# Two transformer blocks in float32: the moving rows of the matmuls put at other addresses

## The chip, the core and the metric

The kernel runs on one core of a Trainium2 chip. The metric is the time of one execution on the device in microseconds (us), as the median of several runs; beside it stands one execution taken by the hardware profiler, which gives the trace. The engines are TensorE (PE; its loads of the stationary operand are listed apart as PEld), VectorE (DVE), ScalarE (ACT), GpSimd (POOL) and SyncE (SP), which issues the loads of the weights.

## The reference

One sequence of 256 tokens with 1024 channels goes through two blocks, each of two layers. In short form:

```python
def first_block(h):                       # 2 layers
    h = h + 0.5 * swiglu(rmsnorm(h), w_gu, w_down)          # 1024 -> 2 x 2816 -> 1024
    u = rmsnorm(h) @ w_in                                   # conv, latent attention, two gates
    h = h + (sigmoid(g_conv) * y_conv + sigmoid(g_mla) * y_mla) @ w_o
    h = h + 0.5 * swiglu(rmsnorm(h), w_gu, w_down)
    h = h + sigmoid(rmsnorm(h) @ w_ple_gate) * (p @ w_ple_proj)

def second_block(h):                      # 2 layers
    u = rmsnorm(h) @ w_in_2               # sparse attention, convolution, pooling
    h = h + rmsnorm(mix @ w_out_2)
    h = h + rmsnorm(square(relu(rmsnorm(h) @ w_up_2)) @ w_down_2)   # 1024 -> 4096 -> 1024
    h = h + sigmoid(h @ ple_gate_2) * (p @ ple_proj_2)
```

All is float32. Nearly all the work is products of the 256 tokens with weight matrices.

## The kernel before

**Tiling.** Activations lie transposed: 128 channels across the partitions, 256 tokens along each. A tensor of 1024 channels is KD = 8 such rows of 256 numbers, 1024 bytes in each partition. Weights come in chunks of 128 x 2048 numbers by DMA into `raw` (3 buffers); ScalarE rounds them into a high part `w_hi` (L800), VectorE puts the rest into a low part `w_lo` (L1313), both in rings of 4 chunks of 8192 bytes. Activations are split in the same way into `xh` and `xl` (the normed input), `hh` and `hl` (the hidden values of a feed-forward step), `gh` and `gl` (the input of the last gate) and a number of smaller pairs.

**Matmuls.** `product` (L2025 to L2032) makes one 128 x 256 tile of a product from pairs: for each row k of the input it issues three matmuls, L2028 (high weights, high row), L2029 (high weights, low row), L2030 (low weights, high row). The weights are the stationary operand, the row of activations is the moving one, so each matmul reads 256 moving numbers per partition while the 128 columns of the next stationary operand are loaded. `project` and `halves` (L2048, L2058) go through all 8 rows for one half of a unit, then again for the other half: 48 matmuls a chunk. `pair` (L2070) takes two chunks together and goes row by row, so that each row is used in four triples, twelve matmuls, before the next. `accumulate` (L2122) multiplies the hidden rows into the banks of `acc`: for each of 8 output tiles two rows, 48 matmuls a step; `hidden(p)` (L2135) gives rows 2p and 2p + 1 in even and odd steps. A gated feed-forward has 11 steps, and there are four of them; the MLP of the second block has 16 steps and there are two. In the second block some products take tokens as the stationary operand (`token_half`, L2367): there `xh` and `xl` are loaded as weights and the weights move.

**Order.** TensorE's order is written out by hand, the two blocks in turn; the other engines follow by semaphores. Nothing in the order around the change depends on addresses.

**Memory.** Tensors lie one behind the other in each partition in the order of their declarations (L307 to L330), each at the next multiple of 32 bytes: `raw`, `w_hi`, `w_lo`, `h`, `xh`, `xl`, then the constants and small ones, `ka`, `kb`, `vp`, `pw`, the float32 arena `fa` and the arena `ra` of split values. `cut` (L332) makes a view into an arena at an offset counted in numbers of 4 bytes. `xh`, `xl`, `hh`, `hl`, `gh` and `gl` have rows of ROW = 260 numbers, 1040 bytes, of which 256 are used (L59, L311, L312, L352, L382). All other split rows in `ra` follow each other without a gap, 1024 bytes apart: the latents (L370), the merged branches `mh` and `ml` (L380), which `w_o` multiplies, and others.

Of the kernel before, what the change touches and what calls it, by code (L numbers as in the profile page):

```python
# [34 lines left out]
F32R = mybir.dt.float32r  # L35
# [5 lines left out]
P = 128  # L41
T = 256
TB = T // P
D = 1024
KD = D // P
# [10 lines left out]
CH = 2048  # L56
WORK = 4

ROW = T + 4  # L59
EPS = 1e-6  # L60
LN_EPS = 1e-5
NEG = -1e30
# [235 lines left out]
def build(nc, ins, out):  # L298
    with ExitStack() as ctx:
        def sb(name, shape, dt=F32):  # L300
            return ctx.enter_context(nc.sbuf_tensor(name, shape, dt))
# [6 lines left out]
        w_hi = sb("w_hi", [P, RING, CH], F32R)  # L308
        w_lo = sb("w_lo", [P, RING, CH], F32R)
        h = sb("h", [P, KD, T])  # L310
        xh = sb("xh", [P, KD, ROW], F32R)[:, :, 0:T]  # L311
        xl = sb("xl", [P, KD, ROW], F32R)[:, :, 0:T]  # L312
        consts = sb("consts", [P, C_KEPT])
        rot_r = sb("rot_r", [P, 2, P], F32R)
        zero_r = sb("zero_r", [P, P], F32R)
# [14 lines left out]
        ra = sb("ra", [P, 10240], F32R)  # L330

        def cut(arena, at, *dims):  # L332
            n = 1
            for d in dims:
                n *= d
            v = arena[:, at:at + n]
            if len(dims) == 2:
                v = v.rearrange("p (a b) -> p a b", a=dims[0])
            if len(dims) == 3:
                v = v.rearrange("p (a b c) -> p a b c", a=dims[0], b=dims[1])  # L340
            return v

        ident = consts[:, C_ID:C_ID + P]
        ones = consts[:, C_ONES:C_ONES + P]
        mask1 = consts[:, C_MASK:C_MASK + 384]
# [3 lines left out]
        lneps_col = consts[:, C_COL + 3:C_COL + 4]  # L349

        gs, si, us, hid = (cut(fa, i * 1024, 2, 2, T) for i in range(4))
        hh, hl = (cut(ra, i * 4 * ROW, 2, 2, ROW)[:, :, :, 0:T] for i in range(2))  # L352
        sq = cut(fa, 4096, KD, T)

        lat = cut(fa, 0, 6, T)
# [23 lines left out]
        krph, krpl = ra[:, 7680:7936], ra[:, 7936:8192]  # L379
        mh, ml = cut(ra, 0, KD, T), cut(ra, 2048, KD, T)  # L380

        gh, gl = (cut(ra, 4 * ROW * 4 + i * KD * ROW, KD, ROW)[:, :, 0:T] for i in range(2))  # L382

        pp = cut(fa, 0, KD, T)
        gate = cut(fa, 2048, 4, 2, T)
# [2276 lines left out]
```

## Time and profile before

| what | value |
|---|---|
| median of 3 runs | 1977.84 us (1977.26 to 1979.76) |
| the profiled execution, first to last instruction | 1978.2 us |
| TensorE busy | 1935.2 us (98%), 16060 matmuls |
| VectorE busy | 1350.9 us (68%) |
| ScalarE busy | 996.9 us (50%) |
| GpSimd busy | 237.4 us (12%) |
| mean granted clock of TensorE | 0.994 of full speed |
| DMA | 329.57 MB, 167 GB/s in the mean |

A matmul's row in the trace covers about 0.28 us, though the next begins some 0.12 us later: matmuls overlap, and their ends are modelled. What a matmul costs is therefore read from the distance between starts, or from the number of matmuls in a window of known length.

### The profile page before, as it was taken

How to read it: one execution, taken by the hardware profiler on the slowest of the kernel's cores; microseconds unless marked ns; L12 is line 12 of the kernel's file. 1: busy time of each engine (PE TensorE's matmuls, PEld its weight loads, DVE VectorE, ACT ScalarE, POOL GpSimd, SP SyncE). 2: the span in 40 equal slices, each digit the busy share in tenths (PEclk: the TensorE clock that was granted, in tenths of full speed). 3: DMA queues.
4: the chain of work that ended last, by engine and by line, in shares of the span. 5: the costliest groups of instructions: out<-in, count | busy, mean ns of one | idle time of the engine just before them, and what ended most of it. 6: DMA issues, size and time to landing. Idle time of an engine off the chain costs nothing.

```text
span 1978.2 us, 36952 instructions
## 1 busy us (share of the span) xinstructions
PE 1935.2 (98%) x16060; PEld 1916.9 (97%) x16060; DVE 1350.9 (68%) x1608; ACT 996.9 (50%) x1233; POOL 237.4 (12%) x168
## 2 busy tenths in 40 slices
PE   8999999999999999999999999998999999899999
PEld 8999999999999999999999999898999999799998
DVE  6655777775559655687785557896855589676556
ACT  5443545563437444545554445776533466654443
POOL 3000100010002000100010001473100016710000
PEclk9999999999999999999999999999999999899999
DMA  8555454465554655544556554424555543237551
GB/s 278 199 180 182 144 174 160 133 211 192 192 183 156 213 182 183 183 137 143 171 171 213 185 181 152 158 67 132 170 187 187 166 152 113 70 112 231 191 183 53
DMA packets 246533, 329.57 MB, mean 167 GB/s; under 512 B 6246, under 2 KB 218788, under 8 KB 246372
## 3 DMA queue, kind: packets, MB, share of 16 engines
q1 hardware_dynamic: 246018, 326.79, 50.0%
q8 instruction: 127, 2.08, 0.4%
q0 software_dynamic: 96, 0.26, 0.1%
q10 hardware_dynamic: 258, 0.16, 0.0%
q14 instruction: 34, 0.28, 0.0%
HBM read 326.14 MB, written 1.05 MB: 165 GB/s over the span
## 4 chain that ended last, share of the span: by engine, by line
PE 79%; DVE 12%; POOL 3%; ACT 3%; DMA 1%; issue 1%; SPq 0%; POOLq 0%; DVEq 0%; ACTq 0%
PE work L2028 17%; PE work L2029 17%; PE work L2030 17%; PE acc L2028 9%; PE acc L2030 9%; PE acc L2029 9%; DVE w_lo L1313 4%; POOL fa L747 2%; ACT w_hi L800 1%; DVE ra L1326 1%; DMA raw<-in_w_in_dram 1%; DVE xl L1347 1%; DVE fa L1358 1%; POOL fa L741 1%; PE acc L2105 1%
## 5 line engine op out<-in xcount | busy, mean ns | idle before, releaser
L1313 DVE TENSOR_TENSOR w_lo<-raw,w_hi 128x2048 fp32r<-128x2048 f32 (+2 forms) x313 | 709.8, 2271 | 107.8 <-ACT w_hi L800 105.8
L2028 PE MATMUL work<-xh,w_hi 128*128 128x256 f32 x2560 | 721.8, 282 | 9.6 <-DVE w_lo L1313 6.1
L2029 PE MATMUL work<-xl,w_hi 128*128 128x256 f32 x2560 | 718.6, 281 | 0.0
L2030 PE MATMUL work<-xh,w_lo 128*128 128x256 f32 x2560 | 717.0, 280 | 0.0
L800 ACT ACTIVATE w_hi<-raw 128x2048 fp32r<-128x2048 f32 (+2 forms) x313 | 576.6, 1849 | 165.4 <-PE work L2030 74.6
L2028 PEld LDWEIGHTS work<-xh,w_hi 128*128 128x128 f32 x2560 | 482.3, 188 | 13.9 <-issue 8.0
L2029 PEld LDWEIGHTS work<-xl,w_hi 128*128 128x128 f32 x2560 | 483.0, 189 | 0.3
L2030 PEld LDWEIGHTS work<-xh,w_lo 128*128 128x128 f32 x2560 | 483.1, 189 | 0.0
L2028 PE MATMUL acc<-ra,w_hi 128*128 128x256 f32 x1352 | 380.1, 281 | 0.0
L2030 PE MATMUL acc<-ra,w_lo 128*128 128x256 f32 x1352 | 379.7, 281 | 0.0
L2029 PE MATMUL acc<-ra,w_hi 128*128 128x256 f32 x1352 | 378.9, 280 | 0.0
L1358 DVE TENSOR_TENSOR fa<-work,rstd 128x512 f32<-128x512 f32 x168 | 114.8, 688 | 287.1 <-PE work L2030 286.5
L2029 PEld LDWEIGHTS acc<-ra,w_hi 128*128 128x128 f32 x1352 | 255.5, 189 | 0.0
L2030 PEld LDWEIGHTS acc<-ra,w_lo 128*128 128x128 f32 x1352 | 254.8, 188 | 0.0
L2028 PEld LDWEIGHTS acc<-ra,w_hi 128*128 128x128 f32 x1352 | 254.3, 188 | 0.0
L721 POOL TENSOR_TENSOR fa<-fa 128x512 f32<-128x512 f32 x36 | 62.7, 1742 | 1457.7 <-DVE xl L1347 828.6
L2028 PE MATMUL work<-ra,w_hi 128*128 128x256 f32 x616 | 175.0, 284 | 0.6 <-DVE ra L1345 0.5
L2029 PE MATMUL work<-ra,w_hi 128*128 128x256 f32 x616 | 173.6, 282 | 0.0
L2030 PE MATMUL work<-ra,w_lo 128*128 128x256 f32 x616 | 173.6, 282 | 0.0
L2028 PEld LDWEIGHTS work<-ra,w_hi 128*128 128x128 f32 x616 | 117.1, 190 | 1.6 <-DVE ra L1345 1.4
L2029 PEld LDWEIGHTS work<-ra,w_hi 128*128 128x128 f32 x616 | 117.1, 190 | 0.1
L2030 PEld LDWEIGHTS work<-ra,w_lo 128*128 128x128 f32 x616 | 117.2, 190 | 0.0
(302 smaller groups left out, 2324.7 us busy)
## 6 DMA issues: line engine op xcount, KB each, us to landing
raw<-in_ffn_w_gu_dram SPq DMA_DIRECT2D x88, 1024.0 KB, 5.1
raw<-in_w_in_dram SPq DMA_DIRECT2D x52, 1024.0 KB, 5.5
raw<-in_ffn_w_down_dram SPq DMA_DIRECT2D x44, 1024.0 KB, 4.9
raw<-in_w_up_dram SPq DMA_DIRECT2D x32, 1024.0 KB, 5.3
raw<-in_w_down_dram SPq DMA_DIRECT2D x32, 1024.0 KB, 4.9
raw<-in_w_mla_out_dram SPq DMA_DIRECT2D x8, 1024.0 KB, 5.5
raw<-in_w_o_dram SPq DMA_DIRECT2D x8, 1024.0 KB, 4.9
raw<-in_w_ple_gate_dram SPq DMA_DIRECT2D x8, 1024.0 KB, 5.0
```

The costliest lines, as they stand in the source:

```text
L721: gp.tensor_tensor(sq[:, 0:2, :], sq[:, 0:2, :], sq[:, 2 * b:2 * b + 2, :], ALU.add).then_inc(fold_step.sem, 1)
L741: gp.tensor_tensor(taps[(j - 1) % 3], yp[:, :, j:j + T], weight, ALU.mult).then_inc(own_tap.sem, 1)
L747: last = gp.tensor_tensor(cacc, cacc, taps[(j - 1) % 3], ALU.add)
L800: act.activation(w_hi[:, s, 0:tiles * cols], raw[:, r, 0:tiles * cols], ACT.Copy).then_inc(hi_done.sem, 1)
L1313: v.tensor_tensor(w_lo[:, s, 0:n], raw[:, r, 0:n], w_hi[:, s, 0:n].bitcast(F32), ALU.subtract).then_inc(lo_done.sem, 1)
L1326: v.tensor_tensor(dst, src, hi.bitcast(F32), ALU.subtract).then_inc(unit_taken.of(unit), 1)
L1347: v.scalar_tensor_tensor(lo[:, k, :], h[:, k, :], column(here, gain + k), hi[:, k, :].bitcast(F32), ALU.mult, ALU.subtract).then_inc(xl_re ...
L1358: v.tensor_tensor(dst, bank2(unit), over(scale_row, 2), ALU.mult).then_inc(unit_taken.of(unit), 1)
L2028: pe.matmul(dst, ah, bh, start=start and i == 0, stop=False, skip_group_check=not group)
L2029: pe.matmul(dst, ah, bl, start=False, stop=False, skip_group_check=not group)
L2030: last = pe.matmul(dst, al, bh, start=False, stop=stop and i == len(pairs) - 1, skip_group_check=not group)
L2105: last = pe.matmul(dst, ones, src[:, k, :], start=k == 0, stop=k == KD - 1)
```

## The change

The spacing of 260 numbers goes. `xh` and `xl` become views into one tensor `x_rows` of 4124 numbers, at offsets 28 and 2076, with rows 256 numbers (1024 bytes) apart. `hh`, `hl`, `gh` and `gl` are cut from `ra` with rows of 256 numbers at the offsets 0, 1024, 4160 and 6208. Since `x_rows` is shorter than `xh` and `xl` were together, all tensors behind it, `ra` among them, move along. No instruction is added, removed or moved in the order; only addresses differ.

```diff
--- before.py
+++ after.py
@@ -56,7 +56,9 @@
 CH = 2048
 WORK = 4
 
-ROW = T + 4
+X_SIZE, X_ROW, X_AT = 4124, 256, (28, 2076)
+H_ROW, H_AT = 256, (0, 1024)
+G_ROW, G_AT = 256, (4160, 6208)
 EPS = 1e-6
 LN_EPS = 1e-5
 NEG = -1e30
@@ -308,8 +310,7 @@
         w_hi = sb("w_hi", [P, RING, CH], F32R)
         w_lo = sb("w_lo", [P, RING, CH], F32R)
         h = sb("h", [P, KD, T])
-        xh = sb("xh", [P, KD, ROW], F32R)[:, :, 0:T]
-        xl = sb("xl", [P, KD, ROW], F32R)[:, :, 0:T]
+        x_rows = sb("x_rows", [P, X_SIZE], F32R)
         consts = sb("consts", [P, C_KEPT])
         rot_r = sb("rot_r", [P, 2, P], F32R)
         zero_r = sb("zero_r", [P, P], F32R)
@@ -340,6 +341,12 @@
                 v = v.rearrange("p (a b c) -> p a b c", a=dims[0], b=dims[1])
             return v
 
+        def rows_at(arena, at, n, row):
+
+            return cut(arena, at, n, row)[:, :, 0:T]
+
+        xh, xl = (rows_at(x_rows, at, KD, X_ROW) for at in X_AT)
+
         ident = consts[:, C_ID:C_ID + P]
         ones = consts[:, C_ONES:C_ONES + P]
         mask1 = consts[:, C_MASK:C_MASK + 384]
@@ -349,7 +356,7 @@
         lneps_col = consts[:, C_COL + 3:C_COL + 4]
 
         gs, si, us, hid = (cut(fa, i * 1024, 2, 2, T) for i in range(4))
-        hh, hl = (cut(ra, i * 4 * ROW, 2, 2, ROW)[:, :, :, 0:T] for i in range(2))
+        hh, hl = (rows_at(ra, at, 4, H_ROW).rearrange("p (a b) t -> p a b t", a=2) for at in H_AT)
         sq = cut(fa, 4096, KD, T)
 
         lat = cut(fa, 0, 6, T)
@@ -379,7 +386,7 @@
         krph, krpl = ra[:, 7680:7936], ra[:, 7936:8192]
         mh, ml = cut(ra, 0, KD, T), cut(ra, 2048, KD, T)
 
-        gh, gl = (cut(ra, 4 * ROW * 4 + i * KD * ROW, KD, ROW)[:, :, 0:T] for i in range(2))
+        gh, gl = (rows_at(ra, at, KD, G_ROW) for at in G_AT)
 
         pp = cut(fa, 0, KD, T)
         gate = cut(fa, 2048, 4, 2, T)
```

## Rows read from the trace of the kernel before

**Rows 1.** The page: busy time by engine; the chain by engine and line.

```profile
PE 1935.2 (98%) x16060; PEld 1916.9 (97%) x16060; DVE 1350.9 (68%) x1608; ACT 996.9 (50%) x1233; POOL 237.4 (12%) x168
...
PE 79%; DVE 12%; POOL 3%; ACT 3%; DMA 1%; issue 1%; SPq 0%; POOLq 0%; DVEq 0%; ACTq 0%
PE work L2028 17%; PE work L2029 17%; PE work L2030 17%; PE acc L2028 9%; PE acc L2030 9%; PE acc L2029 9%; DVE w_lo L1313 4%; POOL fa L747 2%; ACT w_hi L800 1%; DVE ra L1326 1%; DMA raw<-in_w_in_dram 1%; DVE xl L1347 1%; DVE fa L1358 1%; POOL fa L741 1%; PE acc L2105 1%
```

**Rows 2.** Groups by line of PE: matmuls (xcount | busy, mean ns).

```profile
L2028 PE MATMUL work<-xh,w_hi 128*128 128x256 f32 x2560 | 721.8, 282 | 9.6 <-DVE w_lo L1313 6.1
L2029 PE MATMUL work<-xl,w_hi 128*128 128x256 f32 x2560 | 718.6, 281 | 0.0
L2030 PE MATMUL work<-xh,w_lo 128*128 128x256 f32 x2560 | 717.0, 280 | 0.0
...
L2028 PE MATMUL acc<-ra,w_hi 128*128 128x256 f32 x1352 | 380.1, 281 | 0.0
...
L2028 PE MATMUL work<-ra,w_hi 128*128 128x256 f32 x616 | 175.0, 284 | 0.6 <-DVE ra L1345 0.5
...
L2028 PE MATMUL work<-w_hi,xh 128*128 128x256 f32 (+1 forms) x224 | 65.1, 291 | 1.9 <-DVE xl L1688 1.9
...
L2028 PE MATMUL acc<-xh,w_hi 128*128 128x256 f32 x128 | 40.7, 318 | 1.7 <-DVE w_lo L1313 1.3 <-DVE xl L1326 0.4
```

**Rows 3.** Windows over moving xh/xl: project, twice, and pair.

```profile
core 0: us, PE busy (x), PEclk, DMA share, GB/s
232.50:260.30 27.80, 27.80 (x239) 1.00 0.24 74
843.50:871.20 27.70, 27.70 (x238) 1.00 0.25 74
...
201.50:212.30 10.80, 10.80 (x94) 1.00 0.27 84
```

**Rows 4.** Windows, same columns: moving gh/gl, then hh/hl.

```profile
1586.00:1605.00 19.00, 19.00 (x164) 1.00 0.44 136
1548.50:1565.00 16.50, 16.50 (x142) 1.00 0.57 192
```

**Rows 5.** Windows, same columns: mh/ml with w_o, both layers.

```profile
384.50:406.50 22.00, 22.00 (x185) 1.00 0.55 174
996.00:1018.00 22.00, 22.00 (x186) 1.00 0.56 177
```

**Rows 6.** Timeline of PE in project: row 7's triple, then row 0's.

```profile
start us, us, engine line op out<-in xcount [idle before <-releaser]
240.35 0.28 PE L2028 MATMUL work<-xh,w_hi 128*128 128x256 f32 x1
240.46 0.28 PE L2029 MATMUL work<-xl,w_hi 128*128 128x256 f32 x1
240.58 0.28 PE L2030 MATMUL work<-xh,w_lo 128*128 128x256 f32 x1
240.69 0.28 PE L2028 MATMUL work<-xh,w_hi 128*128 128x256 f32 x1
240.82 0.28 PE L2029 MATMUL work<-xl,w_hi 128*128 128x256 f32 x1
240.93 0.28 PE L2030 MATMUL work<-xh,w_lo 128*128 128x256 f32 x1
241.05 0.28 PE L2028 MATMUL work<-xh,w_hi 128*128 128x256 f32 x1
```

**Rows 7.** Timeline of PE in pair: row 7, first and last of twelve.

```profile
211.08 0.28 PE L2028 MATMUL work<-xh,w_hi 128*128 128x256 f32 x1
...
212.38 0.28 PE L2030 MATMUL work<-xh,w_lo 128*128 128x256 f32 x1
```

**Rows 8.** Timeline of PE: moving ka/kb, first and last of twelve.

```profile
1265.48 0.28 PE L2028 MATMUL acc<-ka,ra 128*128 128x256 f32 x1
...
1266.78 0.28 PE L2030 MATMUL acc<-kb,ra 128*128 128x256 f32 x1
```

## The prediction

> **What bounds the kernel now.** First the busy shares of the page and its chain [rows 1]: TensorE is busy 1935.2 of 1978.2 us and holds 79% of the chain that ended last, VectorE 12%. The reader sees an engine without free time: only 1978.2 - 1935.2 = 43 us of the span has no matmul under way. Then the groups of matmuls by line [rows 2]: of 16060 matmuls nearly all are three lines of `product` (L2028 to L2030), each 128 x 256, in triples high x high, high x low, low x high. The mean of one, 280 to 284 ns, is no cost, since they overlap; the cost is the distance between starts, the pace. I read paces from the windows: each matmul is shown for about 0.28 us, so a window inside an unbroken stretch holds (length + 0.28)/pace of them, good to one in the count.
>
> Those windows show four paces at full granted clock (1.00, the 2.4 GHz level):
> - xh/xl rows, 16 bytes apart modulo 256 from one row to the next: (27.80 + 0.28)/239 = 117.5 ns and (27.70 + 0.28)/238 = 117.6 [rows 3];
> - the hidden rows hh/hl: 16.78/142 = 118.2 ns; the gh/gl rows: 19.28/164 = 117.6 [rows 4];
> - the merged rows mh/ml, 1024 bytes apart: 22.28/185 and 22.28/186, together 44.56/371 = 120.1 ns [rows 5].
> So the pace does hang on where a row lies, but the whole spread between these stretches is 2.6 ns of 118.
>
> **Where the rows lie.** From the declared sizes, with each tensor put at the next multiple of 32 bytes: weights w_hi and w_lo begin at the same address modulo 256, call it 0, and every 128-column piece does so (steps of 512 bytes). Before: xh row k is at 16k, xl row k at 128 + 16k; hh's four rows at 0, 16, 32, 48 and hl's at 64 to 112; gh at 16k, gl at 128 + 16k; every other row in ra (latents, attention, merged, the projection's p) at 0, and ka, kb 128 away from ra. After: x_rows begins at 0 as xh did, so xh and xl lie at 28 x 4 = 112, every row. The arena: xh and xl took 2 x 8320 = 16640 bytes, x_rows takes 16496, rounded up to 16512; ra comes 128 bytes earlier, to 128. H_AT and G_AT are multiples of 256 bytes, so hh, hl, gh, gl and all other rows of ra lie at 128, not at 112. By the words of the change the distance would be 144 bytes and all rows at 112; by the rounding they are not.
>
> **The change part by part.** Nothing is added or removed: the same instructions, waits, queues and DMAs, element counts unchanged. ACT and VectorE write the new rows with as many elements as before. No wait moves. So the sum is (matmuls of a kind) x (new pace - old pace), one for one, because TensorE has hardly any idle time in front of it to soak up a loss [rows 1]; a gain could be lost in part where the weights' low half (DVE L1313, 4% of the chain [rows 1]) comes last.
> The counts [rows 2] and the loops: moving xh/xl 3 x 2560 + 3 x 128 = 8064. `accumulate` issues 48 a step; 44 gated steps and 32 MLP steps give hh/hl 3648 of the 3 x 1352 = 4056 into acc. The PLE gate's four chunks, 192 a layer, give gh/gl 768. The remaining rows of ra with weights: 4056 + 3 x 616 - 3648 - 768 = 1488.
>
> *xh/xl, 16 steps to constant 112.* No stretch of before has both rows of a pair at 112 for long, so it is bounded by three rows. (a) Row 7, where xh is at 112 and xl at 240: in `project` its triple goes by in 240.69 - 240.35 = 0.34 us, about 114 to 115 ns a matmul [rows 6]; nine such triples in that stretch. Taken over: -2.5 x 8064 = -20 us. (b) The same row in `pair`, where it comes twelve times running: 212.38 - 211.08 = 1.30 us over 11 distances, 118.2 ns [rows 7]; and the whole of that stretch, every row twelve times running, 11.08/94 = 117.9 [rows 3]. Taken over: +0.4 x 8064 = +3.2 us. (c) The stretch at one address for good, but at 0: 120.1 [rows 5]; +2.6 x 8064 = +21 us. I take (b), the only one in which row 7 follows itself as it will after the change. What (a) wins seems to be given back by the neighbours: the next triple takes 241.05 - 240.69 = 0.36 us [rows 6], and the pace over all eight rows is still 117.5.
>
> *Rows of ra, now at 128.* The nearest rows are score products of the second block, moving ka/kb against weights in ra, 128 apart at every matmul: 12 starts from 1265.48, the last at 1266.78, so 1.30/11 = 118.2 ns [rows 8]. But it is a short stretch, and the one at 0 settles at 120.1 when it lasts. With 118.2: hh/hl 0.0 x 3648 = 0; gh/gl +0.6 x 768 = +0.5 us; the other 1488 rows -1.9 = -2.8 us. With 120.1: +1.9 x 3648 = +6.9, +2.5 x 768 = +1.9, others 0. I take 118.2.
> *Where xh/xl are the weights (3 x 224 [rows 2]) and the ka/kb products:* no row at the new distances; between 115 and 120.1 it is within +-2 us. I take 0.
>
> Sum: +3.2 + 0 + 0.5 - 2.8 = +0.9 us on the profiled 1978.2, which is 0.4 above the median 1977.84: about 1979 us.
>
> Against this stands the Trainium skill, "TensorE: Matmul & The Clock Gate", section "Step-by-step: what each phase is for": the running matmul and the next weights are read through two independent ports, so loading weights should take nothing from the matmul. By that rule no address would matter and the sum would be 0. The trace disagrees: 117.5 against 120.1 ns for the same instructions at the same clock [rows 3, 5].
>
> **The rivals.**
> *One address settles badly (slower).* At 0 a lasting stretch sits at 120.1 [rows 5], while rows that wander stay at 117.5 to 118.2 [rows 3, 4]. If what counts is that the address never changes, or if 128 acts as 0 does, the steady rows lose. For: it is the only long constant stretch there is. Against: 112 is another distance, and twelve repeats in a row don't get there [rows 7, 8]. Price: hh/hl and gh/gl alone +6.9 + 1.9, with +3.2 of xh: 1990 us; with xh/xl too, +21 + 6.9 + 1.9: 2008. It turns the sum from the point where runs last well over the twelve matmuls of rows 7 and 8; after the change every run in `project` lasts 48 or more.
> *Row 7's pace holds (faster).* Then 8064 x -2.5 - 2.3 = -22 us: 1956; with half of it 1967. For: [rows 6], nine times alike, and both of its xh matmuls are quick. Against: [rows 7], the same row at 118.2.
> *No address matters, or only the mixture does.* 1978 us. For: 94 matmuls at repeated rows run at 117.9, hardly off the wandering 117.5 [rows 3]; against: [rows 5]. The two-ports rule cited above would give just this.
> *The change doesn't do what it says.* That ra lands at 128 and not at 112 is already in the sum; were the arena at 112 after all, 3648 + 768 + 1488 further matmuls would share xh's fate: +-2.5 x 5904 = +-15 us on top.
>
> **How the numbers follow.** About 0.2% (4 us) is what a measurement of this kernel can tell from no change. The forecast, addresses nearly even out, 1974 to 1982: 0.34. No address matters: 0.08, within the same bounds. Row 7's pace in whole or half, below 1974: 0.29. Steady rows settle badly: 0.29 (only hh/hl and gh/gl near 1990: 0.19; xh/xl as well, near 2008: 0.10). Hence faster 0.29, same 0.42, slower 0.29. The likeliest is the forecast, 1979. The range goes down to 1956, the end of the faster case, and up to 1993, just over the 1990 of the ra rows; left out are the 2008 case and a few parts in a hundred below.
>
> **What would show it.** Windows of the same stretches: xh/xl from 232 us on (117.5 now) tells forecast (about 118), rival (115 or under) and rival (120) apart; hh/hl at 118.2 and the merged rows at 120.1 tell what 128 does. TensorE's idle time should stay near 43 us, and ACT's and VectorE's groups keep their means. Wrong it would be if a constant 112 had a steady pace of its own outside 115 to 120.1, which no row here can exclude; or if a quicker TensorE waited for w_lo.

## The result and the profile after

| | before | after |
|---|---|---|
| median | 1978.8 us (1977.26 to 1981.11, 4 runs) | 1955.48 us (1954.09 to 1956.44, 4 runs) |
| profiled execution, first to last instruction | 1978.2 us | 1954.6 us |
| TensorE busy | 1935.2 us | 1913.5 us |

The ratio is 0.9879 with an interval of 0.9868 to 0.9891: the change makes the kernel 1.2% faster, 23.3 us. The forecast was 1979 us, with a range whose lower end, 1956, the measured time just misses. What follows finds the step that failed.

The page of the changed kernel: busy time by engine, the chain by engine, and the groups of the product's lines (seven lines further down than before, so L2035 to L2037). They answer to [rows 1, 2].

```profile
PE 1913.5 (98%) x16060; PEld 1894.7 (97%) x16060; DVE 1350.7 (69%) x1608; ACT 996.9 (51%) x1233; POOL 235.9 (12%) x168
...
PE 82%; DVE 11%; ACT 3%; POOL 1%; DMA 1%; issue 1%; ACTq 0%; DVEq 0%; POOLq 0%; SPq 0%
...
L2035 PE MATMUL work<-x_rows,w_hi 128*128 128x256 f32 x2560 | 711.9, 278 | 8.1 <-DVE w_lo L1320 5.9
L2036 PE MATMUL work<-x_rows,w_hi 128*128 128x256 f32 x2560 | 706.5, 276 | 0.0
```

VectorE and ScalarE are busy as long as before to 0.2 us; TensorE lost 21.7 of its busy time, and the span 23.6. The three lines of the product over x_rows went from 280 to 282 ns down to 276 to 278. That mean is not a cost, but it moved with the pace. The pace itself is read as before: (length + 0.28)/count in windows over unbroken stretches. In order: x_rows in `project`, twice, and in `pair` [rows 3]; gh/gl and hh/hl [rows 4]; mh/ml in both layers [rows 5].

```profile
229.00:255.70 26.70, 26.70 (x238) 1.00 0.22 65
829.50:856.10 26.60, 26.60 (x236) 1.00 0.23 66
198.60:209.20 10.60, 10.60 (x96) 1.00 0.23 72
1564.50:1583.70 19.20, 19.20 (x164) 1.00 0.43 131
1527.20:1543.50 16.30, 16.30 (x140) 1.00 0.58 194
379.00:400.50 21.50, 21.50 (x184) 1.00 0.55 176
980.80:1002.30 21.50, 21.50 (x183) 1.00 0.57 177
```

The x rows run at 26.98/238 = 113.4, 113.9 and 113.3 ns, where they had 117.5 to 117.9. The others hardly moved: gh/gl 118.8 (117.6 before), hh/hl 118.4 (118.2), mh/ml 118.4 and 119.0 (120.1).

For a ledger, the distance from each matmul to the next was averaged over all unbroken distances at full pace, by what is moved, and multiplied with the counts of the prediction:

| moved | count | before, ns | after, ns | us |
|---|---|---|---|---|
| xh, xl, now at 112 | 8064 | 117.60 | 114.03 | -28.8 |
| hh, hl, now at 128 | 3648 | 118.21 | 118.53 | +1.2 |
| gh, gl, now at 128 | 768 | 117.73 | 118.65 | +0.7 |
| other rows of ra, now at 128 | 1488 | 119.84 | 118.78 | -1.6 |
| weights, with xh/xl as stationary | 672 | 118.21 | 120.02 | +1.2 |

That is -27.3 us, 4 us more than the span shows. Since the order of the matmuls is the same in both kernels, each distance of before can be set against the same one of after. Where both are at full pace (100 to 140 ns), the differences sum to -27.0 us, much as in the ledger. From the first product on, +2.8 us are distances that are at full pace in one kernel and at half pace, or on the way to it, in the other; the first product starts 0.4 us later in after; and +0.2 us are the rest, waits that grew and waits that shrank. Together that is -23.6, the difference of the spans. The matmuls at half pace sit in two places. One is where products of x rows into acc wait for w_lo: 11 us around it in before (the first fence) and in after (the second, last row).

```profile
1698.00:1709.00 11.00, 10.44 (x75) 0.84 0.07 24
...
9.39 1.97 PE L2144 MATMUL work<-zero_r 128*128 128x128 f32 x16
12.65 0.55 PE L2028 MATMUL work<-xh,w_hi 128*128 128x256 f32 x1 [1.29 <-DVE xl L1347]
```

```profile
9.60 3.66 PE L2151 MATMUL work<-zero_r 128*128 128x128 f32 x16
...
9.60:17.20 7.60, 7.60 (x36) 1.00 1.08 345
1675.80:1686.80 11.00, 10.32 (x54) 0.53 0.10 24
```

A granted 0.53 over 11 us is 10.3 us at the lower level (1.2 GHz), 0.84 is 3.5 us, behind a wait of about the same length (TensorE stood for 0.68 us in after and 0.77 in before, both for the low weights). The other place is the start of the kernel: in after 19 distances of the products between 13.4 and 17.2 us are over 200 ns, about twice the usual, in before 13 between 13.0 and 15.6. Ahead of them 16 filler matmuls on `zero_r` run at half pace in after, 3.66 us against 1.97, and that costs nearly nothing: in before TensorE then stands for 1.29 us, waiting for xl, and its first product starts at 12.65 us, that of after at 13.05. The clock records of the trace of after begin only at 17.5 us, and the column counts what has no record as 1.00 (second row of the second fence), so for the start this rests on the distances alone. Why these two stretches came out longer was not tried.

### The profile page after: what moved, and what is told of

It reads as the page before. It is cut to its first block, busy times and chain, and to the rows that moved or that the text cites. A ratio compares the mean times of both kernels' runs of the same rounds, so it can differ in the third digit from the quotient of the medians.

```text
span 1954.6 us, 36952 instructions
## 1 busy us (share of the span) xinstructions
PE 1913.5 (98%) x16060; PEld 1894.7 (97%) x16060; DVE 1350.7 (69%) x1608; ACT 996.9 (51%) x1233; POOL 235.9 (12%) x168
## 3 DMA queue, kind: packets, MB, share of 16 engines
q1 hardware_dynamic: 246018, 326.79, 50.8%
## 4 chain that ended last, share of the span: by engine, by line
PE 82%; DVE 11%; ACT 3%; POOL 1%; DMA 1%; issue 1%; ACTq 0%; DVEq 0%; POOLq 0%; SPq 0%
PE work L2035 18%; PE work L2037 18%; PE work L2036 18%; PE acc L2035 9%; PE acc L2037 9%; PE acc L2036 9%; DVE w_lo L1320 4%; ACT w_hi L807 1%; POOL fa L754 1%; DVE ra L1333 1%; DVE fa L1759 1%; DMA raw<-in_w_in_dram 1%; PE work L2182 1%; DVE x_rows L1354 1%; PE acc L2112 1%
## 5 line engine op out<-in xcount | busy, mean ns | idle before, releaser
L2035 PE MATMUL work<-x_rows,w_hi 128*128 128x256 f32 x2560 | 711.9, 278 | 8.1 <-DVE w_lo L1320 5.9
L2036 PE MATMUL work<-x_rows,w_hi 128*128 128x256 f32 x2560 | 706.5, 276 | 0.0
L2037 PE MATMUL work<-x_rows,w_lo 128*128 128x256 f32 x2560 | 706.5, 276 | 0.0
L2035 PEld LDWEIGHTS work<-x_rows,w_hi 128*128 128x128 f32 x2560 | 481.6, 188 | 12.3 <-issue 7.6
L2036 PEld LDWEIGHTS work<-x_rows,w_hi 128*128 128x128 f32 x2560 | 481.8, 188 | 0.3
L2037 PEld LDWEIGHTS work<-x_rows,w_lo 128*128 128x128 f32 x2560 | 481.5, 188 | 0.0
L2035 PE MATMUL acc<-ra,w_hi 128*128 128x256 f32 x1352 | 380.8, 282 | 0.0
L2037 PE MATMUL acc<-ra,w_lo 128*128 128x256 f32 x1352 | 379.9, 281 | 0.0
L2037 PEld LDWEIGHTS acc<-ra,w_lo 128*128 128x128 f32 x1352 | 254.5, 188 | 0.0
L2035 PEld LDWEIGHTS acc<-ra,w_hi 128*128 128x128 f32 x1352 | 254.4, 188 | 0.0
L2035 PE MATMUL work<-ra,w_hi 128*128 128x256 f32 x616 | 175.2, 284 | 1.4 <-DVE w_lo L1320 0.7
L2037 PE MATMUL work<-ra,w_lo 128*128 128x256 f32 x616 | 173.5, 282 | 0.0
L2035 PEld LDWEIGHTS work<-ra,w_hi 128*128 128x128 f32 x616 | 116.0, 188 | 3.0 <-DVE ra L1352 1.4
L2037 PEld LDWEIGHTS work<-ra,w_lo 128*128 128x128 f32 x616 | 116.0, 188 | 0.0
```

The source lines that it names most:

```text
L2035: pe.matmul(dst, ah, bh, start=start and i == 0, stop=False, skip_group_check=not group)
L2036: pe.matmul(dst, ah, bl, start=False, stop=False, skip_group_check=not group)
L2037: last = pe.matmul(dst, al, bh, start=False, stop=stop and i == len(pairs) - 1, skip_group_check=not group)
```

## The experiments

**Theory A.** What counts is the distance, modulo 256 bytes, from the moving row to the weights; at a distance that stays the same the matmuls settle, within a dozen or so, into a pace of that distance's own, and 112 has a good one. **Rivals.** B: it is enough that the high rows, two of three matmuls, lie at 112. C: 112 has no part in it; the gain is from something else that the change did, the steadiness of the rows or the moved arena.

**All distances, alone.** A kernel with nothing but matmuls of the product's shape: 144 back to back for each distance, each with its own load of weights, from a tensor `weights`; then sixteen distances with weights from one that starts 64 bytes further, `other`; last, sixteen distances with 512 columns.

```python
for i, j in STEPS:                  # row at 16i + 4j bytes from the weights
    run(weights, (i, j), 144)
for i in range(16):
    run(other, (i, 0), 144)
for i in range(16):
    run(weights, (i, 0), 96, 512)   # 512 columns
```

> A kernel that leaves out the whole computation and only measures the pace: TensorE multiplies 16 weight tiles with two rows of 256 numbers that lie at one distance (modulo 256 bytes) from the weights, 144 matmuls a distance, for 64 distances in steps of 4 bytes (tensors m_aw at 0, m_ax at 4, m_bw at 16, ... m_hw at 112, m_pz at 252); then 16 distances with other weights that lie 64 bytes further, and 16 with 512 columns. Theory A (each unchanging distance has a steady pace of its own): about 113.3 ns at m_hw, 118.6 at m_iw (128), 120.0 at m_aw (0) and at m_jw (144); with the weights 64 bytes further the 113.3 moves to the tensor at 176 (m_lw) and m_hw has what 48 had. Rival B (an unchanging address is what helps, and only the weights' own address is bad): one pace everywhere but at m_aw. Rival C (the row's absolute address or its neighbours count): the quick tensor stays m_hw with the other weights too.

The steady paces (mean distance of starts once it repeats), for rows on multiples of 16 bytes:

| distance | 0 | 16 | 32 | 48 | 64 | 80 | 96 | 112 |
|---|---|---|---|---|---|---|---|---|
| ns | 120.0 | 116.7 | 116.7 | 118.3 | 117.8 | 120.0 | 120.0 | 113.3 |

| distance | 128 | 144 | 160 | 176 | 192 | 208 | 224 | 240 |
|---|---|---|---|---|---|---|---|---|
| ns | 120.0 | 118.7 | 117.3 | 119.3 | 113.3 | 119.2 | 118.3 | 117.2 |

Some groups of that kernel: letters a to p stand for 0, 16, ... 240 bytes, w to z for 0, 4, 8, 12 on top. The busy time of a group, divided by 144, is the pace with its start-up in it.

```profile
L72 PE MATMUL acc<-m_gy,weights 128*128 128x256 f32 x144 | 18.9, 294 | 0.0
...
L72 PE MATMUL acc<-m_iw,weights 128*128 128x256 f32 x144 | 17.4, 283 | 0.0
...
L72 PE MATMUL acc<-m_mw,other 128*128 128x256 f32 x144 | 17.2, 281 | 0.0
...
L72 PE MATMUL acc<-m_hw,other 128*128 128x256 f32 x144 | 17.2, 281 | 0.0
...
L72 PE MATMUL acc<-m_hw,weights 128*128 128x256 f32 x144 | 16.5, 275 | 0.0
...
L72 PE MATMUL acc<-m_mw,weights 128*128 128x256 f32 x144 | 16.5, 276 | 0.0
...
L72 PE MATMUL acc<-m_lw,other 128*128 128x256 f32 x144 | 16.5, 275 | 0.0
...
L72 PE MATMUL acc<-m_aw,other 128*128 128x256 f32 x144 | 16.5, 276 | 0.0
```

Only 112 (m_hw) and 192 (m_mw) take 16.5 us; 128 (m_iw) takes 17.4, and 104 (m_gy), off the multiples of 16, 18.9 (130.0 ns steady). With weights 64 bytes further the two good rows are those at 176 and 0 (m_lw, m_aw), again 112 and 192 bytes from their weights, and m_hw falls back to 17.2. So it is the distance, not the address. Of the forecasts 112, 0 and the two readings with shifted weights came true; 128 and 144 came out the other way about, 120.0 and 118.7, and the good pace at 192 was not foreseen.

Of the sixteen distances fourteen have the same pace with either weights. The other two are 16 (116.7 with `weights`, 118.7 with `other`) and 128 (120.0, and 118.6 for m_mw with `other`): a distance can have more than one steady pace. In the changed kernel 128 shows both, in the same product in the two layers, 11.28/95 = 118.7 and 11.28/94 = 120.0 ns:

```profile
264.00:275.00 11.00, 11.00 (x95) 1.00 0.86 274
864.50:875.50 11.00, 11.00 (x94) 1.00 0.85 271
```

The good distances also belong to the 256 columns. With 512 the steady pace is 231.1 ns at 112 and 233.3 at 192, and the lowest, 226.7, is at 0 and 240:

```profile
L72 PE MATMUL acc<-m_hw,weights 128*128 128x512 f32 x96 | 22.3, 392 | 0.0
...
L72 PE MATMUL acc<-m_aw,weights 128*128 128x512 f32 x96 | 21.9, 389 | 0.0
```

**x rows alone.** From the kernel before: only xh and xl move to 112, nothing else changes its address modulo 256.

```diff
-        xh = sb("xh", [P, KD, ROW], F32R)[:, :, 0:T]
-        xl = sb("xl", [P, KD, ROW], F32R)[:, :, 0:T]
+        x_rows = sb("x_rows", [P, 4160], F32R)
+        xh, xl = (x_rows[:, at:at + KD * T].rearrange("p (a b) -> p a b", a=KD) for at in (28, 2076))
```

> The kernel before with xh and xl alone put at 112, 1024 bytes apart, in a tensor as long as both were together, so that nothing behind moves; hh, hl, gh, gl keep rows of 1040 bytes. Theory A: the whole of the change's gain, within a few us of 1955 (hidden rows 118.2 instead of 118.5, gate rows 117.7 instead of 118.7, other rows of ra 119.8 instead of 118.7: together about 0). Rival C (what moved behind x_rows does it): near 1979 us.

Measured: 1955.97 us (1955.13 to 1956.99), ratio 0.9884 (0.987 to 0.9899). The x rows alone are the whole gain; the moved arena is worth nothing, which takes one half of C. The x rows and mh/ml there, 26.98/238 = 113.4 and 21.98/183 = 120.1 ns:

```profile
229.10:255.80 26.70, 26.70 (x238) 1.00 0.22 65
379.20:400.90 21.70, 21.70 (x183) 1.00 0.55 177
```

**x rows steady, but at 0.** From the kernel after.

```diff
-X_SIZE, X_ROW, X_AT = 4124, 256, (28, 2076)
+X_SIZE, X_ROW, X_AT = 4124, 256, (0, 2048)
```

> The changed kernel with xh and xl at the weights' own address (distance 0), still one address for both and 1024 bytes apart. Theory A: x goes from 113.9 to 120.0 ns, +6.1 x 8064 = +49 us, about 2004 us, slower than the kernel before. Rival C (what helps is that everything behind x_rows moved by 128 bytes, and rows at one spacing): about 1955 us.

Measured: 1996.8 us (1994.94 to 1998.5), ratio 1.009 (1.0075 to 1.0105). The x rows run at 28.48/237 = 120.2 ns in the window below. A steady address is not enough, which takes the other half of C: at 0 the same edit costs 17 us (1979.84 was before, beside it). Theory A had 2004, 7 us too many, but not by the pace: against after, distance by distance, the matmuls at full pace are 47.1 us longer here, where A had 49; 5.7 us come back because fewer distances are at half pace than in after. Against before the means by class give 8064 x (119.87 - 117.60) = +18.3 for the x rows and +2.4 for the rest.

```profile
236.20:264.40 28.20, 28.20 (x237) 1.00 0.27 78
```

**High rows at 112, low rows at 240.** The pair of distances that row 7 had before, now for all x rows; the arena back at 0, with hh, hl, gh, gl at 128 as in after.

```diff
-X_SIZE, X_ROW, X_AT = 4124, 256, (28, 2076)
-H_ROW, H_AT = 256, (0, 1024)
-G_ROW, G_AT = 256, (4160, 6208)
+X_SIZE, X_ROW, X_AT = 4156, 256, (28, 2108)
+H_ROW, H_AT = 256, (32, 1056)
+G_ROW, G_AT = 256, (4192, 6240)
```

> The changed kernel with xh at 112 as it is and xl at 240, so that the distance alternates 112, 240, 112, as it did in row 7 of the kernel before, only in every row and for good; hh, hl, gh, gl stay at 128, the other rows of ra go back to 0 (1488 matmuls, about +1.2 ns, +2 us). Theory A (the steady pace belongs to a distance that does not change from one matmul to the next): the pace of x goes from 113.9 to about 117.8, what row 7 had in pair, +31 us, so about 1988 us. Rival B (112 is quick by itself, and two of three matmuls have it): +1.3 x 8064 = +10 us at most, below 1968 us.

Measured: 1986.33 us (1985.62 to 1987.27), ratio 1.0038 (1.0023 to 1.0053). The two `project` stretches, 27.88/236 = 118.1 and 27.98/238 = 117.6:

```profile
234.80:262.40 27.60, 27.60 (x236) 1.00 0.26 75
847.50:875.20 27.70, 27.70 (x238) 1.00 0.26 74
```

Two of three matmuls at 112 gain nothing. B falls, and with it the reading of row 7, below.

**The hidden and the gate's rows at 112 too.** From the kernel after; 60 numbers are 240 bytes, and 128 + 240 = 112 modulo 256.

```diff
-H_ROW, H_AT = 256, (0, 1024)
-G_ROW, G_AT = 256, (4160, 6208)
+H_ROW, H_AT = 256, (60, 1084)
+G_ROW, G_AT = 256, (4220, 6268)
```

> The changed kernel with hh, hl, gh, gl 240 bytes further in the arena, so at distance 112 instead of 128; the other rows of ra stay at 128. Theory A: 3648 + 768 matmuls go from about 118.6 ns to 114, -4.6 x 4416 = -20 us against the changed kernel, about 1935 us. Rivals B and C (unchanging rows are enough, or the gain belongs to x_rows and what moved behind it): no change, about 1955 us.

Measured: 1935.27 us (1933.9 to 1937.32), ratio 0.978 (0.9764 to 0.9797): A's number. hh/hl went from 118.53 to 113.37 ns in the mean, gh/gl from 118.65 to 113.88.

**Every split row at 112, as the words of the change have it.** Two small tensors share one, which moves the arena 32 bytes down, and `ra` becomes a view that starts 16 bytes into its tensor.

```diff
-        joint = sb("joint", [P, 28])
-        cols = sb("cols", [P, 100])
+        both = sb("cols", [P, 128])
+        cols, joint = both[:, 0:100], both[:, 100:128]
...
-        ra = sb("ra", [P, 10240], F32R)
+        ra = sb("ra", [P, 10244], F32R)[:, 4:]
```

> The changed kernel with the whole arena ra at distance 112 (joint and cols share one tensor and ra begins 4 numbers later), so that xh, xl, hh, hl, gh, gl and all other split rows of ra lie at 112. Theory A: the -20 us of the hidden and gate rows and 1488 x -4.8 = -7 us for the rest: about 1928 us. Rivals B and C: no change, about 1955 us. If VectorE's low halves of the weights now come last, less of it arrives: 1935 to 1940 us, with more idle time of TensorE behind w_lo.

Measured: 1929.0 us (1928.83 to 1929.36), ratio 0.9748 (0.9733 to 0.9762), the best of all kernels here: 50.8 us below before, 26.5 below after, and A's number within 1 us. Windows over the x rows, hh/hl, gh/gl and mh/ml, then the first line of the product:

```profile
226.50:253.20 26.70, 26.70 (x237) 1.00 0.23 66
1507.30:1522.90 15.60, 15.60 (x140) 1.00 0.62 203
1543.50:1561.70 18.20, 18.20 (x162) 1.00 0.39 120
375.60:396.20 20.60, 20.60 (x184) 1.00 0.56 182
...
L2035 PE MATMUL work<-x_rows,w_hi 128*128 128x256 f32 x2560 | 710.9, 278 | 11.2 <-DVE w_lo L1320 7.4 <-DVE x_rows L1354 2.1 <-DVE ra L1333 0.9
```

All four kinds now run at 113.4 to 114.1 ns. By the means of the classes this is worth -59.9 us; measured are -50.8. Here the rest went into waits: distances over 240 ns hold 9.1 us more than in before, beyond the pace of one matmul each, and the line's idle time rose from 9.6 [rows 2] to 11.2 us, most of it for w_lo. TensorE is 49.8 us without a matmul, against 43.0 before and 41.1 in after. The other engines begin to show.

**Every split row at 192.** From the kernel after; the x rows move up by 20 numbers, 80 bytes, their tensor grows by as much, and the arena follows to 192.

```diff
-X_SIZE, X_ROW, X_AT = 4124, 256, (28, 2076)
+X_SIZE, X_ROW, X_AT = 4144, 256, (48, 2096)
```

> The changed kernel with xh and xl 48 numbers into x_rows, so at distance 192, and x_rows 80 bytes longer, by which ra begins 64 bytes later and all its rows lie at 192 too. The measurement of paces alone gave 113.33 ns at two distances only, 112 and 192. Theory A: as with all rows at 112, 1929 us, within 4 us. Rival (112 has a merit of its own in this kernel, or the three loads per row spoil 192): x at the 117 to 120 ns of the other distances, 1960 us or more.

Measured: 1938.81 us (1938.18 to 1945.73), ratio 0.9808 (0.9788 to 0.9828). Faster than after, but 10 us above the forecast. In order: `project`, `pair`, hh/hl, mh/ml:

```profile
226.00:253.70 27.70, 27.70 (x237) 1.00 0.25 74
195.70:206.20 10.50, 10.50 (x95) 1.00 0.28 82
1516.60:1532.10 15.50, 15.50 (x140) 1.00 0.62 204
375.50:396.90 21.40, 21.40 (x184) 1.00 0.58 179
```

`project` runs at 27.98/237 = 118.1 ns and mh/ml at 117.8, while `pair` (113.5) and hh/hl (113 to one in the count) have the good pace: the same distance, two steady paces, and no change between them within a stretch. The address of the row does not by itself pick the pace: the same x rows in the feed-forward of the first block run at 10.68/95 and 10.68/91, 113.3 ns in the first layer and 117.8 in the second by their starts.

```profile
43.40:53.80 10.40, 10.40 (x95) 1.00 0.75 264
637.60:648.00 10.40, 10.40 (x91) 1.00 0.57 194
```

**Does the way in decide?** Again matmuls alone: 30 at an entry distance, then 96 at 112, for sixteen entries; the same with 192; then triples as in the product with the high rows at 112 and the low row at each of the sixteen distances.

```python
for rows in (at_112, at_192):
    for i in range(16):
        run(30, lambda q: entry[i])                               # at 16i
        run(96, lambda q: rows[i])
for i in range(16):
    run(144, lambda q: low[i] if q % 3 == 1 else at_112[i])       # low at 16i
```

> Leaves out the whole computation and measures only the pace of back-to-back 128 x 256 matmuls (their result is no output of the reference). Sixteen times: 30 matmuls whose moving row lies at an entry distance from the weights (0, 16, ... 240 bytes modulo 256), then 96 at distance 112; the same again with 96 at 192; then sixteen stretches of 144 in the kernel's own triples, high rows at 112 and the low row at distance 0, 16, ... 240.
> Theory (112 has one steady pace, 192 has two and the matmuls before decide which): the 96 at 112 reach 113.3 ns after about a dozen from every entry, so all sixteen take 96 x 113.3 plus at most 100 ns, 10.9 to 11.0 us; at 192 some entries give 113.3 and others 117.8, 10.9 or 11.3 us. Of the triples only the one with the low row at 112 too stays at 113.3; the others 115 to 120.
> Rival (the good pace needs a lucky entry at 112 too): some of the sixteen stretches at 112 stay at 117 to 120 ns, 11.2 to 11.5 us.
> Rival for the triples (two of three rows at 112 are enough): they all run at 113 to 115.

Windows that begin at a start and hold the last 75 distances of a stretch (100 of the triples); two matmuls more are counted in each, begun before it. In order: 112 entered from 192, 112 entered from 16; 192 entered from 16, 192 entered from 32; triples with the low row at 112, at 128, at 240.

```profile
222.43:230.94 8.51, 8.51 (x77) 1.00 0.01 2
63.64:72.15 8.51, 8.51 (x77) 1.00 0.01 2
...
294.80:303.64 8.84, 8.84 (x77) 1.00 0.01 2
309.54:318.05 8.51, 8.51 (x77) 1.00 0.01 2
...
631.69:643.04 11.35, 11.35 (x102) 1.00 0.00 0
648.27:660.28 12.01, 12.01 (x102) 1.00 0.00 0
768.82:781.04 12.22, 12.22 (x102) 1.00 0.00 0
```

All sixteen stretches at 112 have the window of 8.51 us, 113.5 ns, whatever was before; from the starts they are at 113.33 after at most 13 matmuls. At 192 ten entries give 8.51 and six (16, 48, 64, 80, 96, 224) give 8.84 or 8.85, 117.9 ns, and stay there. Of the triples only the one with all rows at 112 is at 11.35/100 = 113.5; the other fifteen lie between 117.8 and 122.2, a little above the forecast, and the one with the low row at 240 is the slowest. Theory A stands, with one correction: a distance need not have one pace of its own. At 112 one steady pace was seen, at 192 two, and which of them holds was settled within the first few matmuls of a stretch. Each entry has its own copy of the row at 192 here, so this run does not show that the entry alone decides; that it is not the row's address alone is seen in the two layers of the kernel above.

## Why the prediction was wrong

**What bounds the kernel: right.** The sum is matmuls times pace, one for one: 27.3 us by pace gave 23.6 in the span, and most of what lies between is TensorE's own, matmuls at half pace (2.8 us); waits took 0.2. That a gain could be lost in waits for w_lo, as the prediction had it, first shows with every row at 112, where 9.1 us went that way.

**Where the rows lie: right.** ra lands at 128, not at 112 (240 bytes further its rows reach the good pace), and this decided more than the prediction gave it: with ra at 112 another 26.5 us would have been there. The bound for it was +-15.

**Rows of ra at 118.2 from the twelve ka/kb products [rows 8]: right in size, in part by luck.** Measured are 118.5, 118.7 and 118.8, together +0.3 us where the sum had -2.3. But 128 has a second steady pace, the 120.0 of the bare matmuls and of one product in the second layer, and twelve matmuls could not tell which one would hold. The term for xh/xl as weights, taken at 0 within +-2, is +1.2.

**xh and xl: the step that failed.** Of three rows I took (b), twelve matmuls of row 7 in `pair` at 118.2 ns [rows 7], "the only one in which row 7 follows itself as it will after the change", and priced it by the 117.9 of the whole stretch, +3.2 us. It measured -28.8. Two things were wrong in that step. First, row 7 did not follow itself as after: its xl row was at 240, as the prediction itself had written a paragraph earlier, so every third matmul broke the distance. The run of triples shows what 112 and 240 in turn settle into, 122.2 ns, and the x rows so laid out in the kernel run at 118.1. Second, twelve matmuls are too few even for a true 112. This is `pair` in the changed kernel, from the last matmuls of the rows at 128 into the x rows:

```profile
198.36 0.28 PE L2037 MATMUL acc<-ra,w_lo 128*128 128x256 f32 x1
198.48 0.28 PE L2035 MATMUL work<-x_rows,w_hi 128*128 128x256 f32 x1
198.60 0.28 PE L2036 MATMUL work<-x_rows,w_hi 128*128 128x256 f32 x1
...
199.66 0.28 PE L2036 MATMUL work<-x_rows,w_hi 128*128 128x256 f32 x1
199.78 0.28 PE L2037 MATMUL work<-x_rows,w_lo 128*128 128x256 f32 x1
...
200.23 0.28 PE L2035 MATMUL work<-x_rows,w_hi 128*128 128x256 f32 x1
```

From 198.48 to 199.66, ten distances at 112 take 1.18 us, 118 ns each, as in [rows 7]; the good pace is there from 199.78 on (four distances in 0.45 us). So the first dozen of the right arrangement looks like row 7 of the wrong one, and neither tells the steady pace.

**The rival "row 7's pace holds", 1956, had the right time but not the reason.** Its row, one triple in 0.34 us [rows 6], has the low row at 240 as well; held steady, that pair of distances loses (1986.33 us). Its -2.5 ns was the end of the bounds, and the steady 112 lies outside it at -3.6 in the mean and -4.3 once settled. The prediction named this under what would make it wrong, "a constant 112 had a steady pace of its own outside 115 to 120.1, which no row here can exclude", and yet the range ended at the -2.5. From rows that share no distance with the new layout no bound follows; the range should have reached beyond the best pace seen in passing.

**"One address settles badly": real, but elsewhere.** At 0 it does (1996.8 us), and at 128 bare matmuls settled at 120.0. It was the same mechanism with the other sign: which of the sixteen distances is used decides.

**"No address matters": wrong.** The Trainium skill, "TensorE: Matmul & The Clock Gate", section "Step-by-step: what each phase is for", has two independent read ports, so that loading the next weights takes nothing from the running matmul. The runs differ: with one shape, one clock and a load of weights for each matmul the pace lies anywhere from 113.3 to 130.0 ns, and moving the weights by 64 bytes moves the good rows by 64. That the two reads meet in the memory is the natural reading of this; it was argued, not shown.

**Left open.** Why the half-pace stretches at the start and at 1677 us came out longer in after; why the triple of 112 and 240 runs at 122.2 ns alone and at 117.6 to 118.1 in the kernel; and what picks the pace where a distance has two (16, 128 and 192).

## What to carry to other kernels

Where TensorE is busy nearly all the time with matmuls that each load new weights, the start addresses of moving rows and weights are worth a look: a kernel of bare matmuls over the sixteen distances modulo 256 bytes shows in one run which to use, here 2.5% of the time. It has to have the kernel's own shape: what is good at 256 columns was not at 512. Put every moving row at the same good distance, check where rounding lets each tensor begin, and take a distance that is reached from any entry (112) rather than one that has a second pace (192). A pace must be read from a stretch longer than its start-up; a dozen matmuls of a mixed stretch told nothing about a steady one.

## What the runs showed of the hardware

- At a constant distance of 112 bytes the starts of 128 x 256 matmuls settle to 113.33 ns, 272 periods of the 2.4 GHz level for 256 columns; at 0 they settle to 120.0 ns, 288 periods. The way there takes up to 13 matmuls, at 114 to 130 ns each.
- Distances off the multiples of 16 bytes gave 116.7 to 130.0 ns; the worst of all was 104 bytes, 8 away from the best.
- One distance can have two lasting paces: 113.3 and 117.8 ns at 192 bytes, 118.6 and 120.0 at 128.
- With 512 columns other distances are good: 226.7 ns at 0 and 240 bytes, 231.1 at 112, 233.3 at 192.
- At the lower level (1.2 GHz) the layouts do not differ: the x rows' starts are 213 to 214 ns apart, 256 periods, in before (13.0 to 15.6 us, rows 16 bytes apart) and in after (granted 0.53 from 1675.80 to 1686.80 us, all rows at 112).
